# A decoder trunk on one core: loads in smaller pieces at the start, the last block by token part, and the two-pass query projection

**Profiler page.** One profiled execution on the slowest core, in us unless ns is written; L12 is line 12 of the kernel. 1 busy time (PEld: TensorE's weight loads), 2 busy tenths in 40 slices (PEclk: granted clock), 3 DMA queues, 4 the chain that ended last, 5 costly groups with the idle time before them and its releaser, 6 DMA issues.

```text
span 2455.2 us, 32236 instructions
## 1 busy us (share of the span) xinstructions
PE 2414.5 (98%) x12665; PEld 2036.1 (83%) x12665; DVE 1469.2 (60%) x1786; ACT 1200.6 (49%) x1597; POOL 331.9 (14%) x442
## 2 busy tenths in 40 slices
PE   8999999999999999999999999999999999999997
PEld 7888887788888888888888877788888888888886
DVE  5546554556656556878756556566655555555555
ACT  6544455445544444544545444555645444444444
POOL 0033220010467000434310100000000000000000
PEclk9999999999999999999999999999999999999999
DMA  8555564464555566666685779864565555566563
GB/s 299 198 180 176 185 205 166 150 201 141 182 189 191 189 193 199 208 214 209 216 272 187 209 234 243 254 222 138 192 194 193 192 188 188 188 189 193 191 195 104
DMA packets 322866, 482.27 MB, mean 196 GB/s; under 512 B 18020, under 2 KB 165028, under 8 KB 322628
## 3 DMA queue, kind: packets, MB, share of 16 engines
q1 hardware_dynamic: 303860, 453.35, 56.9%
q0 software_dynamic: 4464, 15.40, 2.1%
q10 hardware_dynamic: 14432, 12.00, 1.7%
HBM read 464.51 MB, written 20.39 MB: 197 GB/s over the span
## 4 chain that ended last, share of the span: by engine, by line
PE 95%; DVE 3%; ACT 1%; DMA 1%; issue 1%; SPq 0%; DVEq 0%; ACTq 0%
PE acc L540 20%; PE acc L542 20%; PE acc L541 20%; PE acc L948 18%; PE acc L951 9%; PE at L593 2%; PE tp L569 2%; DVE wlo L1666 1%; PE at L920 1%; PE acc L920 1%; PE tp L593 1%; PE acc L831 1%; PE acc L829 1%; PE acc L830 1%; ACT whi L1127 0%
## 5 line engine op out<-in xcount | busy, mean ns | idle before, releaser
L1666 DVE TENSOR_TENSOR wlo<-raw,whi 128x1024 fp32r<-128x1024 f32 x824 | 1039.7, 1265 | 857.4 <-ACT whi L1127 854.9
L1127 ACT ACTIVATE whi<-raw 128x1024 fp32r<-128x1024 f32 x824 | 871.5, 1061 | 958.6 <-PE acc L542 613.0
L540 PE MATMUL acc<-whi,yt_hi 128*128 128x512 f32 x1472 | 578.6, 393 | 5.2 <-DVE yt_lo L1831 4.2
L542 PE MATMUL acc<-whi,yt_lo 128*128 128x512 f32 x1472 | 573.9, 390 | 0.0
L541 PE MATMUL acc<-wlo,yt_hi 128*128 128x512 f32 x1472 | 573.8, 390 | 0.0
L948 PE MATMUL acc<-x,whi 128*128 128x512 f32 x1920 | 481.3, 392 | 0.0
L948 PEld LDWEIGHTS acc<-x,whi 128*128 128x128 f32 x1920 | 346.0, 189 | 64.0 <-issue 1.6
L540 PEld LDWEIGHTS acc<-whi,yt_hi 128*128 128x128 f32 x1472 | 277.0, 188 | 64.7 <-issue 6.3
L542 PEld LDWEIGHTS acc<-whi,yt_lo 128*128 128x128 f32 x1472 | 276.8, 188 | 58.2
L541 PEld LDWEIGHTS acc<-wlo,yt_hi 128*128 128x128 f32 x1472 | 277.0, 188 | 55.7
L540 PE MATMUL acc<-whi,x 128*128 128x512 f32 x736 | 293.1, 398 | 3.6 <-DVE wlo L1666 3.6
(11 more groups left out here) (219 smaller groups left out, 1451.5 us busy)
## 6 DMA issues: line engine op xcount, KB each, us to landing
raw<-in_mlp_w SPq DMA_DIRECT2D x256, 1024.0 KB, 5.4
raw<-in_ab_w_in SPq DMA_DIRECT2D x56, 1024.0 KB, 4.9
raw<-in_cd_w_in SPq DMA_DIRECT2D x32, 1024.0 KB, 6.0
raw<-in_xa_wkv SPq DMA_DIRECT2D x16, 1024.0 KB, 6.7
raw<-in_ab_w_out SPq DMA_DIRECT2D x16, 1024.0 KB, 5.1
raw<-in_cd_w_out SPq DMA_DIRECT2D x16, 1024.0 KB, 6.6
raw<-in_xa_wq SPq DMA_DIRECT2D x8, 1024.0 KB, 5.1
ca_d<-arena ACTq DMA_DIRECT2D x16, 288.0 KB, 2.9
```

Of the source, the lines that this page charges most:

```text
L540: pe.matmul(a, xh, whi[:, w, kk], start=opens and kk == 0, stop=False)
L542: last = pe.matmul(a, xl, whi[:, w, kk], start=False, stop=closes and kk == 1)
L1127: act.activation(split_weights(whi, kind, i), half_weights(raw, kind, i), ACT.Copy)\
L1666: dve.tensor_tensor(split_weights(wlo, kind, i), half_weights(raw, kind, i), split_weights(whi, kind, i).bitcast(F32), ALU.subtract).then_ ...
```

**Old kernel.**

| | before |
|---|---|
| median of three runs | 2455.51 us (2455.38 to 2456.51) |
| the profiled execution's own time | 2457.35 us |
| its span | 2455.2 us |
| TensorE matmul busy | 2414.5 us (98%) |
| VectorE busy | 1469.2 us (60%) |
| ScalarE busy | 1200.6 us (49%) |
| mean DMA rate | 196 GB/s |
| granted TensorE clock, mean | 0.998 |

**Task.**

```python
def rmsnorm(x, g):
    return x * lax.rsqrt(jnp.mean(x * x, axis=-1, keepdims=True) + EPS) * g

def cross_attention(xn, memn, wq, wkv, wo):            # 4 heads of 128
    q = (xn @ wq).reshape(b, l, 4, 128)                # wq 2048 x 512
    k, v = jnp.split(memn @ wkv, 2, axis=-1)           # wkv 2048 x 1024
    p = jax.nn.softmax(einsum('blhd,bmhd->bhlm', q, k) * 128 ** -0.5, axis=-1)
    return einsum('bhlm,bmhd->blhd', p, v).reshape(b, l, 512) @ wo

def reference(x, mem, ...):
    memn = rmsnorm(mem, norm_mem)
    h = x
    for layer in range(2):
        h = h + mixer(rmsnorm(h, norm_mix[layer]))     # attention and retention; then state space and convolution
        h = h + cross_attention(rmsnorm(h, norm_xattn[layer]), memn, xa_wq[layer], xa_wkv[layer], xa_wo[layer])
        h = h + square(relu(rmsnorm(h, norm_mlp[layer]) @ mlp_w1[layer])) @ mlp_w2[layer]
    return rmsnorm(h, norm_final)
```

**Patch.** The start: identity first, then the first memory block and the first slab in two pieces each, and the small loads after the second slab. The gain row of the memory norm is loaded by ScalarE's queue, and the other gains are transposed within the first unit.

```diff
-            for r0, src in ((MIX, norm_mix), (XAT, norm_xattn), (MLP, norm_mlp)):
-                sp.dma_start(grow[r0:r0 + 32, :], ...).then_inc(cst["grow"], 16)
-            sp.dma_start(grow[MEM:MEM + 16, :], norm_mem...).then_inc(cst["grow"], 16)
-            sp.dma_start(crow[0:24, :], conv_w[0]...).then_inc(cst["grow"], 16)
-            load_mem(0)
-            load("full", xa_wkv[0], [0], first=True, hook=lambda i: load_mem(1 + i) if i < 3 else None)
+            for e in range(2):
+                sp.dma_start(memt[:, :, e * L:(e + 1) * L], ...).then_inc(mem_in[0] if e else mem_first, 16)
+                sp.dma_start(raw[:, 0, 2 * e:2 * e + 2], xa_wkv[0][e * L:(e + 1) * L, 0:NB]
+                             ...).then_inc(raw_landed[0] if e else raw_first, 16)
+            for i in range(1, RING):
+                load_mem(i)
+                slab(i, xa_wkv[0][i * NB:(i + 1) * NB, 0:NB], True)
+                if i == 1:
+                    small_loads()
...
             mem_block(0)
-            mem_block(1)
...
-                    if u == 0 and i in (0, 2):
-                        mem_block(2 + i // 2)
+                    if u == 0 and i in (0, 2, 4):
+                        mem_block(1 + i // 2)
+                    if u == 0 and i == 1:
+                        gain_rows()
```

```diff
+Q_ORDER = [(0, 0), (1, 0), (2, 0), (0, 1), (1, 1), (2, 1), (3, 0), (3, 1)]
+Q_DONE = [Q_ORDER.index((hh, 1)) + 1 for hh in range(4)]
...
+                        for e, (hh, kh) in enumerate(Q_ORDER[2 * i:2 * i + 2]):
+                            sp.dma_start(half_weights(raw, kind, 2 * i + e),
+                                         w[kh * 1024:(kh + 1) * 1024, hh * P:(hh + 1) * P]
+                                         ...).then_inc(raw_landed[i], 16)
...
-                    o = acc[:, 2 * ((b0 + hh // 2) % 2) + hh % 2, 0:L]
+                    o = acc[:, 2 * ((b0 + hh // 2) % 2) + hh % 2, :]
                     for kk in range(8):
-                        xh, xl = (v[:, k0 + kk, :] for v in xt)
-                        pe.matmul(o, w_hi[:, kk, :], xh, start=i < 4 and kk == 0, stop=False)
-                        pe.matmul(o, w_hi[:, kk, :], xl, start=False, stop=False)
-                        last = pe.matmul(o, w_lo[:, kk, :], xh, start=False, stop=i >= 4 and kk == 7)
+                        pe.matmul(o.rearrange("p (a n) -> p a n", a=2), w_hi[:, kk, :], x2[:, :, k0 + kk, :],
+                                  start=kh == 0 and kk == 0, stop=False)
+                    for kk in range(8):
+                        last = pe.matmul(o[:, 0:L], w_lo[:, kk, :], x2[:, 0, k0 + kk, :],
+                                         start=False, stop=kh == 1 and kk == 7)
...
-                    if i == 5:
+                    if i == 4:
                         scores(0)
-                    if i == 6:
+                    if i == 5:
                         scores(1)
                         turn(0)
-                    if i == 7:
+                    if i == 6:
                         scores(2)
                         head_out(0)
                         turn(1)
+                    if i == 7:
+                        head_out(1)
                         scores(3)
-                        head_out(1)
+                        turn(2)
...
+                def query_sum(hh):
+                    dve.wait_ge(half_used, h0 + Q_DONE[hh])
+                    par_ = (b0 + hh // 2) % 2
+                    dve.tensor_reduce(qT[:, hh, :], acc[:, 2 * par_ + hh % 2, :].rearrange("p (a n) -> p n a", a=2),
+                                      AX.X, ALU.add).then_inc(acc_free[par_] if hh % 2 else q_ready, 1)
```

```diff
+            def final_pair(tok):
...
+                for i in range(4, 8):
+                    pe.wait_ge(lo_ready, p.at("half", i + 1))
+                    last = half(i, 0)
+                    if i % 2:
+                        last.then_inc(tail_done, 1)
+                for i in range(4, 8):
+                    half(i, 1).then_inc(half_used, 1)
...
-            add_block(2, 2, -2, 14)
-            add_block(3, 1, 0, 14)
-            mean_square(7)
-            rms(7, root_count(7))
...
+            for t in range(TOK):
+                for n in (2, 3):
+                    dve.wait_ge(*((half_used, p.at("half", 2 * n - 6)) if t else (tail_done, n - 1)))
...
+                inverse_root(rstd[:, 7, t:t + 1], 1, root_count(7) + t, t).then_inc(rstd_ready, 1)
+                dve.wait_ge(rstd_ready, 8 + t)
+                dve.scalar_tensor_tensor(out=fin[:, t, D // 2:D], in0=h[:, t, D // 2:D], scalar=rstd[:, 7, t:t + 1],
+                                         in1=gfin[:, D // 2:D], op0=ALU.mult, op1=ALU.mult).then_inc(fin_ready, 1)
...
+                hb = fin[:, t, 0:D // 2]
+                act.activation(hb, hb, ACT.Copy, scale=rstd[:, 7, t:t + 1]).then_inc(fin_act, 1)
+                act.wait_ge(fin_act, t + 1)
+                act.dma_start(out[0][t * P:(t + 1) * P, 0:D // 2], hb).then_inc(out_done, 16)
```

More of the change, by code:

```diff
@@ L149, in trunk @@
         crow = view(4224, 128)
+        mrow = view(4352, 128)
         s5row = view(4352, 128)
@@ L262, in trunk @@
         act_step, dve_step, pool_step = sem("act_step"), sem("dve_step"), sem("pool_step")
-        cst = {n: sem(f"ld_{n}") for n in ("id", "cst", "grow", "mem", "x", "s5", "ff", "tri", "dsk", "gf")}
+        cst = {n: sem(f"ld_{n}") for n in ("id", "cst", "grow", "mrow", "mem", "x", "s5", "ff", "tri", "dsk", "gf")}
         dec_in = [sem(f"dec_in{b}") for b in range(2)]
@@ L356, in half_weights @@
         def half_weights(t, kind, i):
-            if kind == "heads":
+            if kind in ("heads", "query"):
                 return t[:, i // 2].rearrange("p a n -> p (a n)").rearrange("p (k h n) -> p h k n", k=8, h=2)[:, i % 2]
@@ L364, in split_weights @@
             v = t[:, i % RING]
-            return v.rearrange("p a n -> p (a n)").rearrange("p (k n) -> p k n", k=8) if kind == "heads" else v
+            return v.rearrange("p a n -> p (a n)").rearrange("p (k n) -> p k n", k=8) if kind in ("heads", "query") else v
         def parity(p, back):
@@ L384, in load @@
                 for i in range(RING):
+                    if kind == "query":
+                        sp.wait_ge(lo_ready, p.at("half", 2 * i + 2 - 8))
+                        for e, (hh, kh) in enumerate(Q_ORDER[2 * i:2 * i + 2]):
+                            sp.dma_start(half_weights(raw, kind, 2 * i + e),
+                                         w[kh * 1024:(kh + 1) * 1024, hh * P:(hh + 1) * P]
+                                         .rearrange("(k p) n -> p k n", p=P)).then_inc(raw_landed[i], 16)
+                        continue
                     if kind == "heads":
@@ L441, in load_mem, with small_loads @@
                     :, :, b * NB:(b + 1) * NB]).then_inc(mem_in[b], 16)
-            load_mem(0)
-            load("full", xa_wkv[0], [0], first=True, hook=lambda i: load_mem(1 + i) if i < 3 else None)
+            sp.dma_start(ident[:, :], eye).then_inc(cst["id"], 16)
+            for e in range(2):
+                sp.dma_start(memt[:, :, e * L:(e + 1) * L], mem[0].rearrange("(t p) n -> p t n", p=P)[
+                    :, :, e * L:(e + 1) * L]).then_inc(mem_in[0] if e else mem_first, 16)
+                sp.dma_start(raw[:, 0, 2 * e:2 * e + 2], xa_wkv[0][e * L:(e + 1) * L, 0:NB]
+                             .rearrange("(k p) n -> p k n", p=P)).then_inc(raw_landed[0] if e else raw_first, 16)
+            def small_loads():
+                for r0, src in ((MIX, norm_mix), (XAT, norm_xattn), (MLP, norm_mlp)):
+                    sp.dma_start(grow[r0:r0 + 32, :], src.rearrange("l (k p) -> (l k) p", p=P))\
+                        .then_inc(cst["grow"], 16)
+                sp.dma_start(crow[0:24, :], conv_w[0].rearrange("s (k p) -> (s k) p", p=P)).then_inc(cst["grow"], 16)
+            for i in range(1, RING):
[3 more added lines that the diff above has]
+                    small_loads()
+            p.bump("half", 8)
+            p.bump("unit")
             for dst, src in ((mask[:, :], causal), (cs[:, :, :, :], rope.rearrange("p (a t n) -> p a t n", a=2, t=TOK)),
@@ L456, in _ @@
                 load("full", ab_w_out[0], [n * NB], order=OUT_ORDER)
-            load("heads", xa_wq[0], [0])
+            load("query", xa_wq[0], [0])
             load("mixed", xa_wo[0], [n * NB for n in range(4)])
@@ L505, in _ @@
             load("pair", cd_w_out[0], [2 * NB, 3 * NB])
-            load("heads", xa_wq[1], [0])
+            load("query", xa_wq[1], [0])
             load("mixed", xa_wo[1], [n * NB for n in range(4)])
             mlp(1)
[L510 to L513, removed]
+            for t in range(TOK):
+                sp.wait_ge(fin_ready, t + 1)
+                sp.dma_start(out[0][t * P:(t + 1) * P, D // 2:D], fin[:, t, D // 2:D]).then_inc(out_done, 16)
             sp.wait_ge(out_done, 16 * BLOCKS)
@@ L530, in unit @@
```

(159 more changed lines are left out.)

123 lines of the change are left out of this document (60 added, 63 removed).

**Predicted.** TensorE, busy for 98% of the span, was taken to bound the kernel. Start -4, query matmuls -1.6, heads sooner -1.5 and end -4 took 2455.5 to 2444.4 us; predicted 2444.5 us, range 2441 to 2449.

**Outcome.** Change in run time: -0.31%.

| | before | after |
|---|---|---|
| median | 2456.75 us (2455.38 to 2457.54, 8 runs) | 2449.07 us (2446.88 to 2451.37, 8 runs) |
| the profiled execution's own time | 2457.35 us | 2448.97 us |
| its span | 2455.2 us | 2447.2 us |
| TensorE matmul busy | 2414.5 us | 2415.6 us |
| VectorE, ScalarE busy | 1469.2, 1200.6 us | 1474.7, 1198.0 us |

The ratio is 0.9969, with a 95% interval of 0.9959 to 0.9980. The kernel is 7.7 us faster. The forecast was 2444.5 us, with a range up to 2449.0.

What follows compares the result with a forecast made beforehand.

Steps and rivals of the forecast that it cites:

- The start: Start of kernel: first weight matmul from near 14 to near 9 us, about 1 us given back; net -4 us.
- The end: After the last matmul: half the add and squares saves 1.4 us, one megabyte less to store 2.6; net -4 us.
- The matmuls with both token parts in one pass: Query projections: a group of matmuls goes from 0.36 to 0.347 us; over 128 groups -1.6 us.
- heads taken one half sooner: Query stages: removes some of about four 1.13 us TensorE waits over both layers; net -1.5 us after VectorE's sums.
- VectorE's sum: Query stages: summing the two halves, an estimated 0.7 us a head, gives back part of the waits removed.
- The way to the slower side that was named: Query weights in 128-column pieces arrive late, starving TensorE 1 us at each of 16 halves; with stalled first unit, about 2461 us.

**Why the prediction was right on the ends and wrong on the queries.**

The main cause of the 7.7 us is the two ends: 4.4 us of the span came behind the last matmul, and 4.4 ahead of the first query matmul, some 3 of them from the start's edits. The two new query stages (from the first query matmul to the first MLP matmul of each layer) take back 2.1 us instead of giving 3.1, and that is why 2444.5 was forecast and 2449.07 measured. The start gave about 1 us less than forecast too; gains of 1.0 and 1.3 us that nobody forecast hide part of both.

- The start was to give 4 us, by the first weight matmul moving from 14 to 9 us, less 1 us of transposes put behind it. It moved from 13.94 to 9.05, and the first query matmul from 553.40 to 549.03. With the start alone put back the kernel took 2451.57 us, 2.5 more; its first weight matmul came 4.7 us later and its first query matmul 3.15. So the start's edits give some 3 us: the mechanism holds, and what is given back behind the first weight matmul was 1.6 us, not 1. Another 1.0 us ahead of the queries is a wait that before had at 482.55 us. The changed kernel and all variants lack it, and in all of them, the one with the old start too, TensorE waits for each tile of activations just before its first use (below: tile by tile), where before it waited for both tiles of a weight half at once. That this took the wait away is not shown.
- The end was to give 4 us, by half the add and squares and one megabyte to store instead of two. The time from the last matmul's start to the end of the span went from 13.6 to 9.2 us. With the end alone put back the kernel took 2454.32 us, 5.3 more. The mechanism and the size hold.
- The matmuls with both token parts in one pass were to give 1.6 us. A half takes 1680.81 - 1678.01 = 2.80 us where it took 2.87, so 16 halves give 1.1 us. The mechanism holds, and the size is a third short.
- The step that failed is the next one: that heads taken one half sooner would remove waits, that VectorE's sum would give back part of that, and that 1.5 us would be left. Its 0.7 us a head was right (0.683 measured), but it was priced as work and not by its place. Head 3's sum stood, in VectorE's order, behind the split of a weight half into high and low part, which in turn waited for ScalarE: VectorE was idle for 0.61 us, split from 578.25 us and summed from 579.39, while TensorE needed the sum from about 578.5. TensorE stood still for 1.67 us in layer 0 and 1.36 us in layer 1 ahead of head 3's scores, and for 1.85 us in layer 1 ahead of head 0's. The two stages grew by 0.6 and 1.5 us.
- The forecast had no term for the clock. After the 1.67 and the 1.85 us wait the granted clock stood at 0.50, the lower level of 1.2 GHz, before it rose again, and each time 1.7 us of matmul time went. In the kernel before, where TensorE waits at most 1.14 us in these stages, it stayed at 1.00 in them.
- That the order is the cause, and not VectorE's load, was shown by moving head 3's sum ahead of that one split and changing nothing else: 2444.18 us, 4.9 us less. The stages then took 57.60 and 60.97 us, together 3.3 us less than before, where 3.1 were forecast. That the kernel time of 2444.18 us lies within 0.3 us of the forecast is partly luck, since it holds the gains of 1.0 and 1.3 us that the forecast did not have. Head 0's sum is another matter: moved ahead by itself it gave about 1.1 us (2447.96), within the spread of the runs, and beside the other it gave nothing (2444.43). Its wait came back as one of 1.50 us for the softmax, whose row maximum itself stood behind a split and head 1's sum on VectorE. Whether moving that too would help was not tried.
- With the whole query stage put back and both ends kept, the kernel took 2446.66 us: the new stage, as written, costs 2.4 us against the old one with tile-by-tile waits, though the intervals of the two times overlap. Its two stages took 59.34 and 60.20 us, 2.3 us less than before, and the tile-by-tile waits are the only edit left in them. So of the 3.3 us that the stages gave once head 3's sum was moved, 2.3 could be had by these waits alone, a term that the forecast did not have.
- The way to the slower side that was named, query weights in narrow pieces landing late and a stalled first unit, did not come: no trace shows TensorE waiting for a query half.
- 1.3 us that nobody forecast came between the stages. Before, TensorE waited 1.15 us for a transfer of the state space part at 1437 us; none of the seven traces of the changed kernel and its variants shows this wait. What removed it stays open.

The Trainium skill, page PSUM — Partial Sum Buffer, section "Engine vs sequencer instructions", says that the queues of ScalarE, VectorE and GpSimd are strict FIFO. By that rule a sum cannot pass a split that still waits, and the traces agree: moving the one instruction in the order took the 1.67 us wait away.

What stays open is when the clock falls. The traces of the changed kernel and its variants have ten waits of 1.67 to 1.85 us in the query stages, and five were followed by a fall: the same 1.85 us wait of layer 1 with one in the changed kernel and without one where head 3's sum was moved. No fall was seen there without such a wait. So a share of the 4.9 us is clock time that a wait made possible. The mean granted clock of each timed run gives a rough size. In the changed kernel it is 0.997 in two runs, one of them the profiled one with its two falls, 0.998 in four and 0.999 in two, of 2446.88 and 2448.16 us. With head 3's sum moved it is 0.999 in one run, of 2443.43 us, whose trace has no fall ahead of the last matmul, and 0.998 in three, of 2444.01 to 2444.67. The runs at 0.999 are 3.5 to 4.7 us apart, so by these few runs most of the 4.9 us is the wait itself (1.67 + 1.36 us in the traces) and the smaller part the clock. Three decimals are too coarse to count the falls of a run.

**What to carry to other kernels.**

When an engine is given a new piece of work that the critical engine waits for, cost it by its place in that engine's order: what stands ahead of it, and what that waits for. Here 0.7 us of work was harmless for head 3, and the same work behind a split of 1.2 us cost 4.9 us over two layers, the lower clock included. Give work that nobody is short of, such as a prefetched split, the later place. And look at the granted clock around every wait of TensorE that a change creates, since a wait of 1.7 us was followed by up to 1.7 us more of lost matmul time.

**What the runs showed of the hardware.**

- Waits of TensorE of 1.67 to 1.85 us in the query stages were followed by the lower clock in five of ten cases; those of up to 1.51 us there, never. A fall cost 1.6 to 1.7 us of time. The Trainium skill, page TensorE: Matmul & The Clock Gate, section "What's actually happening", has two clock levels, 1.2 and 2.4 GHz, and the lower one when the engine has been idle. The rows agree on the levels (0.50 and 1.00), and half of these waits passed without a fall.
- At the start the 512-column matmuls of the changed kernel begin 0.43 us apart until 13.48 us and 0.23 apart soon after, while the granted clock from 3 to 14 us reads 1.00:

```profile
9.00:14.00 5.00, 4.95 (x12) 3.88 (x13) 2.10 (x3) 2.36 (x4) 0.00 (x0) 1.00 1.06 381
```

  Eight such matmuls take 3.58 us at a granted clock of 0.50 in layer 1, which is the same first pace. So this column doesn't show the lower level of the first stretch.
